# When the bank that holds the column sums of squares is handed back after a norm of 512 columns

**Profile.** How to read it: one execution, slowest core, us unless ns; L and a number is a source line. 1 busy time by engine, 2 the same in 40 slices (tenths; PEclk the granted TensorE clock), 3 DMA queues, 4 the chain that set the end, 5 groups by cost and what they waited for, 6 DMA issues and landing times. The chain is left out here.

```text
span 3589.0 us, 42501 instructions
## 1 busy us (share of the span) xinstructions
PE 3326.9 (93%) x17466; PEld 2618.6 (73%) x17466; DVE 1573.2 (44%) x2407; ACT 1178.4 (33%) x1908; POOL 116.2 (3%) x148
## 2 busy tenths in 40 slices
PE   7898899999999899999988999989999968799998
PEld 5555587888887566788877677778887746688886
DVE  2134544434255255545454442244335446444344
ACT  2134423223133244433334422232223414332232
POOL 0012200000000022000000100000000000000000
PEclk9899999999998999999988997789999988889999
DMA  6500014432112100222321011122332210122321
GB/s 253 201 1 1 1 48 153 153 112 94 59 65 82 70 1 7 83 95 94 99 74 65 31 36 36 36 76 95 96 98 71 71 57 1 65 77 94 95 99 59
DMA packets 74031, 269.28 MB, mean 75 GB/s; under 512 B 9064, under 2 KB 9832, under 8 KB 72560
## 3 DMA queue, kind: packets, MB, share of 16 engines
q1 hardware_dynamic: 73840, 266.57, 22.0%
HBM read 264.44 MB, written 2.10 MB: 74 GB/s over the span
## 5 line engine op out<-in xcount | busy, mean ns | idle before, releaser
L420 PE MATMUL PS<-room,WHI 128*128 128x512 f32 (+1 forms) x7200 | 2056.9, 382 | 50.5 <-DVE room L704 13.8
L420 PEld LDWEIGHTS PS<-room,WHI 128*128 128x128 f32 x7200 | 1277.1, 192 | 343.2 <-issue 93.1
L420 PE MATMUL PS<-room,WLO 128*128 128x512 f32 (+1 forms) x3600 | 1246.8, 376 | 0.0
L420 PEld LDWEIGHTS PS<-room,WLO 128*128 128x128 f32 x3600 | 642.5, 191 | 131.2
L376 DVE TENSOR_TENSOR WLO<-RING,WHI 128x1024 fp32r<-128x1024 f32 x371 | 453.4, 1222 | 435.2 <-ACT WHI L367 434.4
L367 ACT ACTIVATE WHI<-RING 128x1024 fp32r<-128x1024 f32 x371 | 390.2, 1054 | 548.9 <-PE PS L420 531.8
L826 DVE SCALAR_TENSOR_TENSOR H<-PS,VEC,H 128x511 f32<-128x511 f32 (+1 forms) x132 | 83.1, 658 | 311.5 <-ACT H L804 311.5
L804 ACT ACTIVATE H<-PS,VEC 128x512 f32<-128x512 f32 (+1 forms) x132 | 88.4, 704 | 352.9 <-PE PS L420 352.9
L1257 PE MATMUL PS<-room 96*128 96x256 f32 (+1 forms) x432 | 154.3, 476 | 11.2 <-ACT SQ L1368 7.7
L763 DVE SCALAR_TENSOR_TENSOR X<-PS,MOD,X 128x512 f32<-128x512 f32 x96 | 60.5, 659 | 221.2 <-PE PS L420 221.2
L1463 DVE TENSOR_REDUCE room<-PS 128x1 f32<-128x768 f32 (+1 forms) x120 | 101.9, 849 | 100.8 <-PE PS L1257 100.3
(11 more groups left out here) (349 smaller groups left out, 2824.7 us busy)
## 6 DMA issues: line engine op xcount, KB each, us to landing
RING<-in_stream SPq DMA_DIRECT2D x370, 512.0 KB, 3.5
room<-in_w_ada SPq DMA_DIRECT2D x84, 512.0 KB, 5.6
H<-in_w_ada SPq DMA_DIRECT2D x12, 512.0 KB, 4.5
room<-in_consts SPq DMA_DIRECT2D x4, 1024.0 KB, 9.9
room<-in_wq SPq DMA_DIRECT2D x2, 1728.0 KB, 6.8
X<-in_x_in SPq DMA_DIRECT2D x2, 1536.0 KB, 8.6
room<-in_wple SPq DMA_DIRECT2D x2, 1024.0 KB, 5.0
out_dram<-H SPq DMA_DIRECT2D x8, 256.0 KB, 2.1
```

What stands on the lines that cost most here:

```text
L420: mm = pe.matmul(acc, wt[:, w], xt[:, k * xw + lo:k * xw + lo + q], start=(k == 0 and z == 0), stop=(k == kt - 1 and z == 2))
```

**Starting point.**

| | us |
|---|---|
| time, median of 3 runs | 3580.25 |
| lowest and highest | 3579.92, 3586.39 |
| time of the profiled execution | 3591.07 |
| span of the profiled execution | 3589.0 |
| TensorE matmul busy | 3326.9 (93%) |
| TensorE weight load busy | 2618.6 (73%) |
| VectorE busy | 1573.2 (44%) |
| ScalarE busy | 1178.4 (33%) |
| mean granted TensorE clock | 0.943 |

**Reference program.**

```python
def rmsnorm(x, g):
    xf = x.astype(F32)
    y = xf * lax.rsqrt(jnp.mean(xf * xf, -1, keepdims=True) + EPS)
    return (y * g.astype(F32)).astype(x.dtype)

    ...
    return rms_norm(x, g_final)          # end of the first block
    ...
    for layer in range(DEPTH):           # second block
        gains = norm_gains[layer]
        hn = rmsnorm(h, gains[0])
        ...
        h = h + rmsnorm(mix, gains[1])
        hn = rmsnorm(h, gains[2])
        ff = jnp.square(jax.nn.relu(hn @ w_up[layer])) @ w_down[layer]
        h = h + rmsnorm(ff, gains[3])
        ...
```

**Change tried.** The root of a norm gives bank 7 back with the square root's mark when it covers at most 512 columns, and with the last scaled tile's mark otherwise. Bank 6 is given back as before.

```diff
@@ def root(c, squares, over):
             out = c.bank(6, P, t * P) if t < 4 else c.bank(7, P, (t - 4) * P)
             mm = pe.matmul(out, c.RC[:, 8 + t:9 + t].broadcast_to([P, P]), c.ID[:], start=True, stop=True)
         mm.then_inc(*spread.up())
-        c.bank_free[6] = c.bank_free[7] = [over]
+        c.bank_free[6] = [over]
+        c.bank_free[7] = [over] if nt > 4 else [sqrt.at(1)]
```

**Effect.** The edit hardly moved the run time (-0.49%).

The changed kernel takes 3565.87 us (median of 21 runs); the kernel before, timed beside it, takes 3581.9 us (21 runs). The ratio is 0.9951, with a 95% interval of 0.9941 to 0.9962; by the ratio that is 17.5 us less (13.6 to 21.1 us), and the two medians differ by 16.0 us. The forecast was 3563.6 us. All ratios are of fast executions: one of the kernel before (13431 us) and one in each of the first two experiments (10763 and 8394 us) were far slower and are left out of the ratios of the experiments.

The account below looks back on a forecast made before the run. TensorE's late sums, held until the last scaled tile, lie on the path in three places. 4.0 + 6.35 + 6.35 = 16.7 us, less about 0.1 us; 3580.25 - 16.6 = 3563.6 us, range 3559 to 3569 us.

Parts of the forecast that it names:

- Which places count: Only the first block's final norm and two normed adds ahead of feed-forward parts, where LateSquares directly follows a 512-column root.
- The size: First sum follows first square: 4.0 us earlier in the final norm, 6.35 us in each add, 16.7 us in sum.
- the waits between engines: In the three places together, waits between engines take about 0.1 us off the 16.7 us.
- TensorE stays the limit once it has begun: In the late sums, 1.73 us per tile exceeds 0.67 us between scaled tiles and 1.26 us between squares; whole advance arrives.
- Nothing lost behind: Root, next norm and next products hang on the last sum, so the whole advance reaches the root.
- The strongest way to the other side: Products behind each root stay at half clock some 7 us longer: about 3584 us; slower by over 0.2% given 0.02.

Follow-up runs that it names:

- the first two experiments: Against the kernel before: bank 7 given back early everywhere but the three places, ratio 1.0006; then early only in the two normed adds, ratio 0.9970.

**Why the prediction was right.**

The forecast was 3563.6 us, 16.6 us less than before; measured were 3565.87 us, by the ratio 17.5 us less than the kernel timed beside it (13.6 to 21.1 us). That the time itself was met within 2.3 us is partly luck: the forecast started from 3580.25 us, the median of three runs, and 21 runs of the kernel before gave 3581.9 us. What it had right is the saving: 16.37 us in the stretches that the change touches.

**The main cause** is that bank 7 comes back with the square root (the early mark), so that TensorE no longer waits for the last scaled tile before it sums squares in three places: behind the norm that ends the first block, and behind the two normed adds ahead of the feed-forward parts. There its first sum waited 5.45, 9.06 and 9.06 us before the change; it now waits 1.59, 2.85 and 2.85 us, for the first square. From the first scaled tile to the first product of the next stage the traces show 24.25 us falling to 20.36 us, and twice 27.86 us falling to 21.6 us: 16.37 us in all.

**Which places count.** The forecast said that the early mark matters only where the next norm sums its squares tile by tile on TensorE (LateSquares) and stands directly behind the root of a norm of 512 columns: three places. With the early mark put everywhere but there, the ratio to the kernel before was 1.0006 (0.9990 to 1.0021). With it in the two adds alone the ratio was 0.9970 (0.9957 to 0.9983), and the stretches of both adds fell to 21.62 us. In the final norm alone it was 0.9986 (0.9971 to 1.0001): too small for the time to show, but its stretch fell from 24.25 to 20.36 us.

**The size.** The forecast subtracted the end of the first square from the old start of the sums: 4.0 us in the final norm and 6.35 us in each add, less 0.1 us for the waits between engines. Measured were 3.89, 6.23 and 6.25 us. The small rest is that last term, for which the forecast had no row: the sums start 0.14 us after the first square ends (3112.51 against 3111.74 + 0.63 in the last add, 1851.07 against 1850.30 + 0.63 in the final norm). That comes once in each place, 0.4 us in all and not 0.1 us; the sums themselves took 0.02 to 0.04 us less in each place.

**TensorE stays the limit once it has begun.** This is why the whole head start came out at the other end: a tile's sums take 1.72 us and the squares of an add come every 1.26 us. In a pair of kernels with half of the sums of six tiles left out, and so 0.86 us for each of these tiles, one with the late and one with the early mark, the early mark was worth only 5.0 and 5.2 us in the adds, and TensorE waited for squares between tiles. In the final norm, where scaled tiles come every 0.67 us, it was worth 3.88 us, as with all the sums.

**Nothing lost behind.** The advance reaches the products: from the first sum to the first product it is 18.84 us before and 18.81 us after in the final norm, and 18.84 and 18.80 us in the last add.

**The strongest way to the other side** was that the products behind each root would stay at half clock for some 7 us longer, which the forecast put at about 3584 us. They did not: in the first 8 us behind the first product the granted clock was 0.66, 0.78 and 0.65 before and 0.76, 0.80 and 0.66 after, with 24, 28 and 24 products before and 27, 29 and 24 after. The price was also too high for its own condition, as it counts all of the 7 us as lost, three times. Three of these products took 1.28 us at the lower level and 0.69 us at the higher (starts at 3156.21 and 3157.49, and at 3160.91 and 3161.60 us, in the kernel before), so by an estimate from these rows 7 us more at the lower level cost some 3.2 us in each place, and the kernel would have taken about 3573 us: still faster than before.

**VectorE beside the sums.** The sums now write bank 7 while VectorE reads bank 6. The scaling of one tile takes 0.74 us in the last add with the sums beside it and 0.74 us without them. The Trainium skill, "PSUM — Partial Sum Buffer", section "Summary: rules for kernel authors", says that PSUM may be read while a matmul runs if the two are in different banks, with semaphores kept per bank. The trace agrees: the scaling ran beside the sums at the same 0.74 us. Only the wait that joined two banks in one token has gone.

**What to carry to other kernels.**

Where one token gives several banks or buffers back, write down the last reader of each one by itself: here bank 7 waited for readers of bank 6. What an early release brings is read from the row that waits: take the start of the held work and the time at which its own input stood ready; the whole difference arrives only if the held work is slower than what feeds it, otherwise count with the time at which the last input is ready. If the change moves a few stretches by some microseconds in a span of 3.6 ms, measure it by the stretch in the trace, since a whole run scatters more than that.

**What the runs showed of the hardware.**

The same kernel scatters by some 12 us to either side, and the granted clock goes with it. Of the 21 runs of the changed kernel the shortest, 3553.03 us, had a mean granted clock of 0.950, and the longest, 3578.1 us, had 0.941. Much of it lies in one stretch, between the first product behind the final norm and the first scaled tile of the next add: over the seven kernels traced here it took 484.86 to 498.98 us, and 490.86 us in the kernel with the early mark in the adds alone, which up to there does the same as the kernel before (496.29 us). The windows of this stretch in the kernel with the early mark in the final norm alone and in the kernel before (length, busy by engine, granted clock):

```profile
1872.33:2357.19 484.86, 459.84 (x3248) 363.02 (x3248) 189.42 (x358) 167.58 (x280) 17.68 (x24) 0.90 0.15 48
```

```profile
1878.32:2374.61 496.29, 471.45 (x3248) 373.36 (x3248) 189.46 (x358) 167.45 (x280) 17.73 (x24) 0.87 0.15 47
```

The stretch with the same 3248 matmuls took 11.4 us less at a granted clock of 0.90 than at 0.87, while VectorE and ScalarE were equally busy. The Trainium skill, "TensorE: Matmul & The Clock Gate", section "What's actually happening", names two levels, 1.2 and 2.4 GHz, between which the clock changes with how busy the engine was; a mean between the two levels agrees with that. What set it differently in these executions was not tried.

The sums themselves stayed at the lower level from end to end, 0.50 in all six windows, while the records have TensorE busy without a gap for 13.8 us. The busy time in the records does not by itself tell the level. VectorE's scaling did not slow beside them.
